# MLA up-projection units in pairs between pieces of the tile's input projection

## What was changed

In tiles with an up-projection, TensorE runs two units after the 20th, 37th, 54th and 72nd of the tile's 72 input matmuls. ScalarE copies a pair out ahead of each z bank, and waits for the stores ahead of the first pair. VectorE takes the batch's copies ahead of `reduce` and moves `mla_rope_out` behind `tr_out`. The last batch, after the loop, keeps its units together.

```diff
+        UPS_AT = (20, 37, 54, 3 * ZG * KC)
...
-            def z_out(T, s, some_before=True):
+            def z_out(T, s, some_before=True, ups=()):
...
                 for b in range(ZG):
+                    if ups:
+                        mla_out(*ups, slice(2 * b, 2 * b + 2))
                     act.wait_ge(z_psum, 3 * T + b + 1)
...
-            def mla_out(B):
+            def mla_out(B, part):
                 units = FIRST if B is None else FULL
-                wait_stored_m(act, B)
-                for u, (kind, j) in enumerate(units):
+                if part.start == 0:
+                    wait_stored_m(act, B)
+                for u, (kind, j) in list(enumerate(units))[part]:
...
-                    z_out(T, s, some_before=not (first and k == 0))
+                    z_out(T, s, some_before=not (first and k == 0), ups=(batch_of(g, k, first),) if k % 2 == 1 else ())
                     head_std(T)
-                    if k % 2 == 1:
-                        mla_out(batch_of(g, k, first))
...
@@ VectorE
-                    reduce(T, n, s)
                     if k % 2 == 1:
                         B = batch_of(g, k, first)
-                        mla_out(B)
-                        if B is not None:
-                            mla_rope_out()
+                        mla_out(B, slice(0, 8))
+                    reduce(T, n, s)
                     if j == 0:
                         wait_stored_t(dve, g, b)
                     tr_out(T - 1, b, j)
+                    if k % 2 == 1 and B is not None:
+                        mla_rope_out()
                     rope(T, s)
...
@@ TensorE
-                    i.then_inc(z_psum, 1)
+                            if n == 3 * KC:
+                                i.then_inc(z_psum, 1)
+                            done = b * 3 * KC + n
+                            if ups is not None and done in UPS_AT:
+                                mla(*ups, slice(2 * UPS_AT.index(done), 2 * UPS_AT.index(done) + 2))
...
-            def mla(B, U):
+            def mla(B, U, part):
 
                 units = FIRST if B is None else FULL
-                pe.wait_ge(tr_done, U + 1)
-                if B is not None:
-                    pe.wait_ge(mla_d, past(B, BY_DVE))
+                if part.start == 0:
+                    pe.wait_ge(tr_done, U + 1)
+                    if B is not None:
+                        pe.wait_ge(mla_d, past(B, BY_DVE))
...
-                    zz(T, s)
-                    if k % 2 == 1:
-                        mla(batch_of(g, k, first), T - 2)
+                    ups = (batch_of(g, k, first), T - 2) if k % 2 == 1 else None
+                    zz(T, s, ups=ups)
                     tr(T - 1, 1 - s, some_before=not (first and k == 0))
```

More of the change, by code:

```diff
@@ L451, in _ @@
             tr_out(LAST, 1, 1)
-            mla_out(2 * ROUNDS - 1)
+            mla_out(2 * ROUNDS - 1, slice(0, 8))
         @block.vector
@@ L521, in rope, with mla_out @@
                 nc.vector.tensor_tensor(trin[:, s, 0:640], trin[:, s, 0:640], qs[:, :], ALU.add).then_inc(rope_ready, 1)
-            def mla_out(B):
-                wait_stored_m(dve, B)
+            def mla_out(B, part):
+                if part.start == 0:
+                    wait_stored_m(dve, B)
                 units = FIRST if B is None else FULL
-                if B is not None:
+                if B is not None and part.stop == 8:
                     dve.wait_ge(col_loaded, 16 * B + 16)
@@ L530, in mla_out @@
                     acts += kind in BY_ACT
-                    if kind not in BY_DVE:
+                    if kind not in BY_DVE or not part.start <= u < part.stop:
                         continue
@@ L603, in _, with zz @@
         def _(pe):
-            def zz(T, s, some_before=True):
+            def zz(T, s, some_before=True, ups=None):
                 pe.wait_ge(xt_rest, T + 1)
@@ L675, in _ @@
             tr(LAST, LAST % 2)
-            mla(2 * ROUNDS - 1, LAST)
+            mla(2 * ROUNDS - 1, LAST, slice(0, 8))
 def stage_attend(nc, t, mix, mix_loaded):
```

## What the kernel has to compute

```python
z = rms_norm(h) @ w_in                       # 1024 -> 512+128+128+256+128+32
q_a, k_a, v_a, c_q, c_kv, k_r = split(z)
q_a, k_a = rope(rms_norm(q_a)), rope(rms_norm(k_a))
q_b = rms_norm(c_q)  @ w_mla_q_up            # the up-projection: 8 heads x 96
kv  = rms_norm(c_kv) @ w_mla_kv_up           #                    8 heads x 128
```

## Baseline

| what | value |
|---|---|
| profiled execution: its time, its span | 4051.12 us, 4049.3 us |
| TensorE busy, 260 to 320 us | 56.38 of 60 us, granted clock 1.00 |
| VectorE busy, ScalarE busy, same stretch | 35.41 us, 25.15 us |
| one input matmul, start to start | 0.18 us |
| units of one batch: v and v; k and k; n, n, r and s | 1.88; 1.99; 7.17 us |
| `reduce`: its four steps | 0.82, 0.42, 0.28, 0.17 us, then 0.62 us of tables |
| two tiles and a batch (from one `tab` load at 282.37 us to the one at 323.00 us) | 40.6 us |
| TensorE's wait for the last tile's `rope` at the end | 8.0 us |

### Profiler output for the unedited kernel

How to read it: one execution, slowest core, us unless ns; L and a number is a source line. 1 busy time by engine, 2 the same in 40 slices (tenths; PEclk the granted TensorE clock), 3 DMA queues, 4 the chain that set the end, 5 groups by cost and what they waited for, 6 DMA issues and landing times. The chain is left out here.

```text
span 4049.3 us, 53075 instructions
## 1 busy us (share of the span) xinstructions
PE 3724.0 (92%) x16747; PEld 2721.7 (67%) x16748; DVE 2759.5 (68%) x4431; ACT 2378.7 (59%) x4129; POOL 558.6 (14%) x553
## 2 busy tenths in 40 slices
PE   7999948999999999999999999998999479999992
PEld 7888825666666666677767677766888446666661
DVE  5666547888888898878777777854444556666564
ACT  4343303777777777766766767677333045555554
POOL 0000000111111111111110111100000023343330
PEclk9999967999999999999999999999999789999996
DMA  4464662221222212220221122002343068888877
GB/s 168 152 215 161 205 171 78 62 43 25 62 62 62 44 32 54 62 60 7 62 61 41 26 62 50 17 7 70 140 145 125 33 205 240 255 242 235 238 229 275
DMA packets 307899, 453.81 MB, mean 112 GB/s; under 512 B 118198, under 2 KB 245458, under 8 KB 296818
## 3 DMA queue, kind: packets, MB, share of 16 engines
q1 hardware_dynamic: 241766, 359.65, 30.0%
q0 software_dynamic: 18576, 67.64, 7.2%
q10 hardware_dynamic: 47376, 24.26, 2.1%
HBM read 305.48 MB, written 145.85 MB: 111 GB/s over the span
## 5 line engine op out<-in xcount | busy, mean ns | idle before, releaser
L941 ACT ACTIVATE b_p_hi<-b_psS 128x512 fp32r<-128x512 f32 (+1 forms) x1376 | 822.2, 598 | 540.0 <-PE b_psS L1072 531.0
L1072 PE MATMUL b_psS<-b_q,b_k 96*128 96x512 f32 (+3 forms) x3440 | 1047.2, 402 | 4.9 <-DMA b_q<-b_nmxT 2.7
L989 DVE TENSOR_TENSOR b_p_lo<-b_prob,b_p_hi 128x512 fp32r<-128x512 f32 x1152 | 824.9, 717 | 245.0 <-ACT b_prob L944 219.0
L944 ACT ACTIVATE b_prob<-b_psS 128x512 f32<-128x512 f32 (+1 forms) x1376 | 815.2, 592 | 1.1
L1072 PEld LDWEIGHTS b_psS<-b_q,b_k 96*128 96x128 f32 (+3 forms) x3440 | 627.1, 185 | 233.4 <-ACT b_prob L944 7.9
L997 DVE TENSOR_REDUCE b_mx_s<-b_psM 128x1 f32<-128x512 f32 x1024 | 690.1, 686 | 76.3 <-PE b_psM L1103 63.6
L1103 PE MATMUL b_psM<-b_k,b_q 128*128 128x512 f32 (+1 forms) x1280 | 511.7, 421 | 49.6 <-DMA b_v<-V 39.5
L1095 PE MATMUL b_psO<-b_p_hi,b_v_hi 128*65 128x512 f32 x1280 | 514.2, 402 | 16.7 <-DVE b_p_lo L989 15.2
L1095 PE MATMUL b_psO<-b_p_lo,b_v_hi 128*65 128x512 f32 x1280 | 507.6, 397 | 0.0
L1095 PE MATMUL b_psO<-b_p_hi,b_v_lo 128*65 128x512 f32 x1280 | 507.4, 396 | 0.0
L930 POOL TENSOR_TENSOR b_p_lo<-b_prob,b_p_hi 128x512 fp32r<-128x512 f32 x128 | 165.2, 1290 | 1662.4 <-ACT b_prob L944 1662.4
(11 more groups left out here) (247 smaller groups left out, 5228.4 us busy)
## 6 DMA issues: line engine op xcount, KB each, us to landing
e_w_gu<-w_gate SPq DMA_DIRECT2D x32, 1024.0 KB, 7.6
e_w_gu<-w_up SPq DMA_DIRECT2D x32, 1024.0 KB, 9.8
e_w_dn<-w_down SPq DMA_DIRECT2D x32, 1024.0 KB, 13.5
a_x_raw<-xallT SPq DMA_DIRECT2D x25, 512.0 KB, 4.9
a_x<-xall SPq DMA_DIRECT2D x25, 512.0 KB, 4.2
c_o<-O SPq DMA_DIRECT2D x24, 512.0 KB, 4.9
c_x<-xall SPq DMA_DIRECT2D x24, 512.0 KB, 3.3
H<-c_h SPq DMA_DIRECT2D x24, 512.0 KB, 2.6
```

The lines of the kernel that those rows point to most:

```text
L941: nc.scalar.activation(p_hi[0:kn, (s * NI + j) % NP, :], psS[0:kn, j % 2, :], ACT.Exp)
L944: nc.scalar.activation(prob[0:kn, (s * NI + j) % NP, :], psS[0:kn, j % 2, :], ACT.Exp).then_inc(p_ready, 1)
L989: nc.vector.tensor_tensor(out, prob[0:kn, slot, :], p_hi[0:kn, slot, :].bitcast(F32), ALU.subtract).then_inc(lo_ready, 1)
L1072: m = nc.tensor.matmul(psS[0:kn, j % 2, :], kk[s][0:r, k], qq[s][0:r, q], start=n == 0, stop=n == len(passes) - 1)
```

## On the chip

The kernel now needs 1.0% more time.

The changed kernel takes 4088.96 us (median of four runs, 4085.71 to 4094.89), the kernel before 4047.14 us beside it: a ratio of 1.0104, with a 95% interval from 1.0086 to 1.0121. It is slower by about 42 us.

The account below looks back on a forecast made before the run. The prediction took TensorE to set the pace in the steady projection, two tiles taking 40.6 us; its terms, -20 + 6 + 43 + 3 = +32 us, gave 4078 us against 4046, range 4050 to 4096.

Parts of the forecast that it names:

- The old waits inside the up-projection go: TensorE's waits for the v banks (13.9 us) and VectorE (6.9 us) vanish with matmuls between pairs: about -20 us.
- The v pair comes too early for the transposed tile: The v pair needs the tile at 332.1, VectorE's copy ends at 332.7: +0.5 us, eleven times, +6 us.
- The stall for the v bank: Before the k pair, TensorE waits 4.3 us while ScalarE awaits all seven stores, in ten batches: +43 us.
- The last tile's rotation: At the projection's end, the rotation TensorE already waits 8.0 us for comes 3 us later: +3 us.
- The clock: A lower granted clock after the stalls: given room on the range's upper side, no term in the sum.
- The way to the other side: Spread units relieve something upstream, so stores land before the k pair needs the bank: -11 us, 4035 us.

## Looking back

### Why the prediction was right, and where its sum fell short

The main cause of the slower kernel: the v copies wait for all seven stores of the previous batch, of which that of V comes last, and with the units spread through the tile TensorE needs the v bank before those stores have landed. It stood still 37.9 us for that bank in ten batches, and behind nine of the ten waits ran for up to 4 us at little more than half the full clock. With V stored first and each copy waiting for its own stores alone, everything else left as in the change, the kernel took 4032.7 us, 56 us less than the changed kernel and 0.4% less than the one before. The prediction named this cause, gave slower a chance of 0.78 and 4078 us; measured were 4089 us, inside the range.

Point by point:

- *The old waits inside the up-projection go, -20 us.* Right. With 17 input matmuls between pairs the k units no longer wait for the processing of v itself, nor n for VectorE. With the store wait out of the way (V stored first, each group of stores counted apart), two tiles and a batch took 39.01 us instead of 40.65, 1.6 us less, with 0.45 us of the new wait for the transposed tile still in it: 2.1 us a batch gained.
- *The v pair comes too early for the transposed tile, +6 us.* Right: 0.45 us a batch, 4.5 us in all. It went when the first pair was put after the 46th input matmul.
- *The stall for the v bank, 4.3 us in ten batches, +43 us.* Right in mechanism and nearly in size: 37.9 us in ten waits. Nine were between 3.8 and 4.9 us; the last one, whose stores had no loads of x ahead of them, was 0.8 us. The steps of the estimate hold too: the rotation 3.3 us later (3 us expected), 6.8 us from the issue of the last store to the copy that waits for it (6.3 us expected for the landing), and TensorE asking for the bank 9.3 us after the tile's first matmul (9.0 expected). For this last one the prediction took 1.7 us for the v pair, which the table of the kernel before has at 1.88, and wrote 337.5 for a sum that gives 337.4.
- *The last tile's rotation, +3 us.* Right: 11.0 us of waiting instead of 8.0.
- *The clock.* This is the term that was mis-sized: it was left at zero in the sum and only granted room in the range, and it is 14.5 us. Behind all nine stalls of 3.8 us or more the k pair took 3.1 to 3.8 us, not 1.99, which is 14.4 us more in all, and the granted clock there, over stretches of 2 us, was between 0.50 and 0.79. With the same stall filled by 22 idle matmuls (3.98 us) the pair took 1.99 us, and a batch 1.6 us less, 14.5 us in nine. TensorE's busy time over the whole kernel, with the same number of matmuls, says nearly the same: 3735.4 against 3724.0 us, 11.4 us more.

With the measured terms, -20 + 4.5 + 37.9 + 3 + 14.5 = +40 us, and the attention stage starts 40.2 us later. The -20 here are the old waits that went (13.9 + 6.9 us, less 0.6 us that stayed). That the sum closes so well is in part luck: with the store wait out of the way the attention stage starts 17.8 us earlier than before the change (541.69 and 559.51 us), where -20 + 4.5 + 3 gives 12.5, so some 5 us are in no term, and their source stays open. The way to the other side was sized at 4035 us, for stores that land before the k pair wants the bank; no run relieved something upstream to get there, but with the store wait split up, or the pairs placed later, the kernel took 4033 and 4032 us. How much each order, of VectorE and of SyncE, adds to the landing was only partly parted. With the head sums put earlier in VectorE's order, ahead of the copies of the r and s units, the last store was issued 4.5 us after the tile's first matmul, where it was 6.0 us in the changed kernel and 3.3 us before the change, and the mean of the nine long stalls went from 4.1 to 2.3 us. The place of a store in SyncE's order was only altered together with the counting.

The Trainium skill, in "TensorE: Matmul & The Clock Gate", section "Loop structure matters more than you think", warns of a loop in which TensorE stands still for a DMA between its matmuls and then starts again at the low clock. This case's trace agrees (a granted clock of 0.59 and 0.56 after 4.07 us), although the DMA here is a store, and TensorE waits for it only through ScalarE. The Trainium skill also states, in "DMA: Bandwidth & Descriptors", section "Two DMAs through the same engine are not ordered", that issue order gives no order of completion. The kernel with three semaphores does not lean on one, as each of its copies waits for the full count of its own stores. No run here shows stores landing out of order.

### What to carry to other kernels

When work is moved earlier on the engine that sets the pace, list for each moved piece everything that its buffers wait for, through the other engines too: a wait on stores that cost nothing at the end of a tile became the bottleneck when a bank behind it was wanted 20 matmuls in. One semaphore for a whole group of stores makes the first copy wait for the last store; storing first what is wanted first, and giving each buffer its own count, turned a 1.0% loss into a 0.4% gain, and so did placing the pieces later by a single constant. A stall on TensorE has a second price: count the low clock behind it as a term of the sum as soon as the rows of the kernel show the clock falling after an idle time.

### What the runs showed of the hardware

A stall of TensorE of 3.8 to 4.9 us slowed the k pair behind it in each of the nine cases in the changed kernel (3.1 to 3.8 us instead of 1.99); the granted clock in the 4 us from the pair's start was between 0.50 and 0.79 over stretches of 2 us. Stalls of 1.8 to 2.7 us, in the kernel with the head sums earlier, mostly did not: six of nine k pairs behind them ran at full speed. Their length alone does not sort them: the three slow pairs stood behind stalls of 2.17, 2.36 and 2.38 us, three at full speed behind 2.56, 2.64 and 2.69 us. Stalls of up to 1.5 us never did, in the kernel with later pairs, whose clock stayed at 1.00 in every stretch of 60 us from 80 to 500 us.
